# Value products of a sparse attention with the values as the held operand, in a hybrid encoder step on eight cores

## The chip, the cores and the metric

The kernel runs on the eight NeuronCores of one Trainium2 chip. The metric is the device time of the slowest core in microseconds (us). Before the change the median of three runs is 582.6 us (581.57 to 582.97).

## What is computed

One layer of a streaming encoder over 1024 prompt frames and 32 sample frames (the sample has 512 cached frames). Only the part around the change is shown:

```python
scores = where(admissible, indexer_scores(qi, ki, wi), NEG)
_, idx = top_k(scores, topk)                       # 256 keys (prompt), 136 (sample)
logits = einsum('bqhd,bqkhd->bqhk', q, k[idx]) * ATT_DH ** -0.5
p = softmax(logits)                                # 8 heads of 64
out = einsum('bqhk,bqkhd->bqhd', p, v[idx])
mix = concatenate([y_retention, out], -1)          # 512 + 512 columns
x = x + mix @ w_out
x = x + square(relu(rms_norm(x) @ w_up)) @ w_down
y = rms_norm(x)
```

In front of it stand a norm and one wide projection that gives retention queries, keys, values and gates, attention queries, keys and values, and the indexer's inputs.

## The kernel before, in words

Each core owns 128 prompt rows and 4 sample rows and computes their outputs. It also computes the keys and values of all the other rows itself, since cores don't talk to each other. The keys that the indexer did not choose are masked by a large bias, so the attention runs over all 1024 keys (prompt) and 544 keys (sample: 512 cached and 32 new).

The work is one list, `TL`, made by `timeline()`. Every engine walks through the same list and does its part of each item, in that order; an engine that meets a semaphore wait holds back all that stands behind it in its own queue. `product(...)` puts a projection in the list and counts a clock on; `later(n, item)` puts an item behind the n-th product that follows. `settle()` puts what is left at the end.

The attention goes by pairs of heads, `attention(p)` for p = 0 to 3. A pair has four steps i: two heads for the prompt rows (i = 0, 1), two for the sample rows (i = 2, 3). A step has these items:

- `qk`: TensorE makes the scores in two PSUM banks, VectorE adds the bias and takes the row minimum (L1708), ScalarE takes the exponential and its row sum `den` (L1049). The probabilities lie in `pr`, queries on partitions.
- `tr`: TensorE turns four 128x128 blocks of `pr` (a unit; a prompt step has two units, a sample step one of five blocks of 4 rows), through the helper `turn` (L1202) against the identity. ScalarE copies the result rounded to fp32r into `pT` (high part), VectorE writes the rest, turned block less high part (L1719, low part), and behind the last unit of a step it takes the reciprocal of `den` (L1724).
- `pv`: for each key tile two products, high and low part of `pT` held (128x128 or 128x4), the values `[high | low]` moving (128 columns), all added up in one 128x128 block of `O_BANK` (L1379). Then ScalarE scales the right 64 columns with the reciprocal into `y` (heads_out), and VectorE scales and adds the left 64 (L1731). So a head comes out with its rows on partitions.

At the end of the list `("mix", 0)` turns `y` (7 of 8 column blocks, prompt and sample rows apart, 14 turnings) to the form that the output projection takes (`xm`, x_mixed), `("part", b)` for b = 0 to 7 are the output projection over those 7 blocks (L1446, added to x by VectorE L1800), with the last pair of heads between them, and `("mix", 1)` turns the last block, behind which `("O", j)` adds its products (L1455). Items of the last stretch in order: mix 0, kt, ahl, part 0, kt, qk 0, part 1, kt, qk 1, part 2, tr 0 unit 0, part 3, pv 0 unit 0, tr 0 unit 1, part 4, pv 0 unit 1, tr 1 unit 0, qk 2, part 5, pv 1 unit 0, tr 1 unit 1, part 6, pv 1 unit 1, tr 2, qk 3, part 7, pv 2, tr 3, pv 3, mix 1, O 0 to O 3. `kt` turns attention keys, `ahl` splits keys and values in high and low parts (L739, L740 on VectorE).

In pairs 0 to 2, too, `tr` of step 1 stands directly behind `pv` of step 0's second unit, and `tr` of step 2 directly behind `pv` of step 1's second unit. `tr` of step 3 has a projection product between itself and `pv` of step 2, except in pair 3. Ahead of `tr` of step 0 stand: in pair 0 the item `("select", 1)` (five VectorE passes over 4x544, L1577 to L1582), in pair 1 a small product `sm` (L1230), in pair 2 a whole product of 24 matmuls (L1183), in pair 3 `part` 2.

The weights of the last stretch are loaded by SP's queue, and so is x (`x1`, from in_xT_own), which it issues behind the last product of the attention keys.

## Time and profile before

| | |
|---|---|
| median of 3 runs | 582.6 us |
| profiled execution, its own time | 580.73 us |
| span of its slowest core (core 6) | 578.8 us |
| spans of the other cores | 573.4 to 577.4 us |
| TensorE busy | 505.6 us, 87% of the span |
| VectorE busy | 277.3 us, 48% |
| ScalarE busy | 222.9 us, 39% |
| mean granted TensorE clock, core 6 | 0.933 |

The span runs from the first to the last instruction of the core. A matmul's record lasts longer than the time until the next one can start, so what a group of matmuls costs TensorE is read from its start to the start of the group behind it. A group in a timeline can be read that way: start, duration from first start to last end, engine, line, count.

### The profile page before, as it was taken

The numbers are of one execution on the slowest core, as the hardware profiler recorded it, in microseconds if no ns is written. First come the engines' busy times: TensorE is split into PE (matmuls) and PEld (weight loads), VectorE is DVE, ScalarE is ACT, GpSimd is POOL, SyncE is SP. The second block draws the span as 40 slices with busy tenths as digits, with TensorE's granted clock in tenths as the row PEclk, the third lists the DMA queues.
The fourth block names the chain that finished last, engine by engine and source line by source line (L and its number), as shares of the span: only waits on it lengthen the run. The fifth ranks groups of instructions, "written<-read, shape, count | busy, mean of one in ns | idle before, by whom it ended". The sixth has DMA issues, their size and how long they took to land.

```text
span 578.8 us, 10606 instructions; the slowest of 8 cores (573.4 to 578.8 us)
## 1 busy us (share of the span) xinstructions
PE 505.6 (87%) x4023; PEld 456.0 (79%) x4023; DVE 277.3 (48%) x620; ACT 222.9 (39%) x548; POOL 225.3 (39%) x391
## 2 busy tenths in 40 slices
PE   2547988689979796999989999999799999999994
PEld 2334966479969696879768969988587999999994
DVE  1385478999999998433442342114534311100002
ACT  2537556443442523453666454334533311100002
POOL 0463143797996565757734444334300000000000
PEclk9877988787979997999998999999889999999997
DMA  8968210202020220221132120061099789995000
GB/s 246 301 187 260 97 41 35 74 1 83 28 85 2 74 74 0 74 78 47 55 112 76 33 95 1 1 230 55 11 293 327 236 296 353 375 316 207 1 1 38
DMA packets 20834, 70.88 MB, mean 122 GB/s; under 512 B 4232, under 2 KB 11272, under 8 KB 14128
## 3 DMA queue, kind: packets, MB, share of 16 engines
q1 hardware_dynamic: 20784, 70.21, 36.2%
q8 instruction: 32, 0.52, 0.4%
q14 instruction: 18, 0.15, 0.1%
HBM read 68.44 MB, written 1.76 MB: 121 GB/s over the span
## 4 chain that ended last, share of the span: by engine, by line
PE 59%; DVE 26%; issue 5%; ACT 4%; DMA 4%; SPq 1%; POOL 1%; ACTq 0%; DVEq 0%
PE psum L1183 20%; PE psum L1174 20%; DVE mask_bias L1513 6%; DVE mask_bias L1554 6%; PE psum L1202 3%; PE psum L1379 3%; DMA idx_score<-in_xT_other 3%; PE psum L1254 2%; PE psum L1348 2%; PE psum L1446 2%; DVE select_state L1532 2%; DVE select_state L1557 1%; DVE select_state L1559 1%; PE psum L1328 1%; DVE x_split L1622 1%
## 5 line engine op out<-in xcount | busy, mean ns | idle before, releaser
L1183 PE MATMUL psum<-w_split,x_split 128*128 128x256 f32 x1344 | 180.0, 294 | 0.4 <-ACT att_qT L901 0.4
L1183 PEld LDWEIGHTS psum<-w_split,x_split 128*128 128x128 f32 x1344 | 172.2, 200 | 2.8 <-ACT att_qT L901 1.4
L901 ACT ACTIVATE z_tiles<-psum,rms 128x256 f32<-128x256 f32 (+1 forms) x64 | 30.2, 472 | 107.8 <-PE psum L1183 101.1
L728 POOL TENSOR_TENSOR rope_tmp<-z_tiles,sin 128x64 f32<-128x64 f32 (+1 forms) x64 | 22.2, 347 | 97.5 <-ACT z_tiles L901 96.5
L1135 POOL TENSOR_TENSOR w_split<-w_raw,w_split 128x1024 fp32r<-128x1024 f32 (+1 forms) x13 | 47.0, 3613 | 31.8 <-ACT w_split L901 31.4
L1174 PE MATMUL psum<-h,w_late 128*128 128x132 f32 x512 | 58.6, 277 | 0.2
L1174 PEld LDWEIGHTS psum<-h,w_late 128*128 128x128 f32 x512 | 57.9, 190 | 0.8 <-DVE h L1808 0.6
L1174 PE MATMUL psum<-u,w_late 128*128 128x132 f32 x512 | 57.8, 276 | 0.0
L1174 PEld LDWEIGHTS psum<-u,w_late 128*128 128x128 f32 x512 | 57.7, 190 | 0.0
L1183 PE MATMUL psum<-w_split,own_split 128*128 128x256 f32 x336 | 48.0, 304 | 8.5 <-DVE w_split L1628 5.2
L1183 PEld LDWEIGHTS psum<-w_split,own_split 128*128 128x128 f32 x336 | 45.4, 210 | 10.2 <-issue 10.2
L730 POOL TENSOR_TENSOR z_tiles<-z_tiles,cos 128x128 f32<-128x128 f32 (+1 forms) x64 | 33.7, 526 | 5.0
L731 POOL TENSOR_TENSOR z_tiles<-z_tiles,rope_tmp 128x128 f32<-128x128 f32 (+1 forms) x64 | 33.5, 523 | 5.0
L1513 DVE TENSOR_SCALAR_CACHE_REDUCE mask_bias<-heads_out,select_state 128x1024 bf16<-128x1024 bf16 (+1 forms) x34 | 33.4, 1021 | 0.6
L1554 DVE TENSOR_SCALAR_CACHE_REDUCE mask_bias<-heads_out,select_state 128x1024 bf16<-128x1024 uint16 (+1 forms) x32 | 33.4, 1081 | 0.6
L1719 DVE TENSOR_TENSOR att_pT<-psum,att_pT 128x512 fp32r<-128x512 f32 (+2 forms) x32 | 12.9, 425 | 35.9 <-ACT att_pT L901 35.6
L1597 DVE SCALAR_TENSOR_TENSOR u_relu<-psum,rstd_mid 128x264 f32<-128x264 f32 x16 | 6.9, 432 | 46.2 <-PE psum L1174 45.8
L1824 DVE TENSOR_TENSOR x<-psum,x 128x264 f32<-128x264 f32 x4 | 1.7, 432 | 55.9 <-PE psum L1174 55.9
L1379 PE MATMUL psum<-att_v_split,att_pT 128*128 128x128 f32 (+2 forms) x208 | 23.9, 255 | 3.9 <-DVE att_pT L1719 3.9
L739 DVE TENSOR_TENSOR att_k_split<-z_tiles,att_k_split 128x128 fp32r<-128x128 f32 (+1 forms) x39 | 14.2, 363 | 26.8 <-ACT att_v_split L901 26.4
L1379 PEld LDWEIGHTS psum<-att_v_split,att_pT 128*128 128x128 f32 (+2 forms) x208 | 20.3, 150 | 8.5 <-DVE att_pT L1719 4.5
L901 ACT ACTIVATE w_split<-w_raw 128x2048 fp32r<-128x2048 f32 (+1 forms) x14 | 25.4, 1814 | 0.9 <-DMA w_raw<-in_w_chunks 0.9
(220 smaller groups left out, 763.4 us busy)
## 6 DMA issues: line engine op xcount, KB each, us to landing
w_late<-in_w_chunks SPq DMA_DIRECT2D x36, 1024.0 KB, 11.3
w_raw<-in_w_chunks SPq DMA_DIRECT2D x15, 1024.0 KB, 6.0
x_in_more<-in_xT_other SPq DMA_DIRECT2D x5, 512.0 KB, 11.6
heads_out<-in_x_other SPq DMA_DIRECT2D x4, 512.0 KB, 7.2
x_rows<-in_x_other SPq DMA_DIRECT2D x3, 512.0 KB, 6.7
w_raw_more<-in_w_chunks SPq DMA_DIRECT2D x1, 1024.0 KB, 15.2
idx_score<-in_xT_other SPq DMA_DIRECT2D x2, 512.0 KB, 11.8
z_tiles<-in_cache_k_att SPq DMA_DIRECT2D x16, 64.0 KB, 1.8
```

What stands on the lines that cost most here:

```text
L728: eng.tensor_tensor(b[:, :, 0, :], v[:, :, 1, :], tab(s[0], r, heads, half), ALU.mult)
L730: chain(eng.tensor_tensor(flat_d, flat_x, tab(c, r, 2 * heads, half), ALU.mult))
L731: return eng.tensor_tensor(dst, dst, tmp, ALU.add)
L739: eng.tensor_tensor(ks[0:r, n % KS, :, 1, :].bitcast(F32R), z[:, 0, :, :], ks[0:r, n % KS, :, 0, :], ALU.subtract)
L901: return act.activation(out, in_, ACT.Copy, scale=scale)
L1135: pool.tensor_tensor(lo, raw(c)[:, k, 0:w], hi.bitcast(F32), ALU.subtract).then_inc(w_lo_pool, 1)
L1174: ins = pe.matmul(banks[:, b, 0:OWN], w[:, k, b * P:(b + 1) * P], moving(k), start=first and k == 0, stop=last and k == KT - 1)
L1183: ins = pe.matmul(ps[0:r, bank, 0:w], tile_split(t, a, k), halves[:, b, k, 0:w], start=q == 0, stop=q == len(passes) - 1)
L1202: return pe.transpose(out, src, ident[0:r, 0:r])
L1379: ins = pe.matmul(ps[0:M[k], O_BANK, (n % 4) * P:(n % 4 + 1) * P], pT[0:kr, a, 4 * part + j, 0:M[k]], vs[0:kr, p % 2, t, h, :, :].rearrang ...
L1513: ins = dve.tensor_scalar(view(bias, k), view(upper, k), one(t, k).bitcast(F32), float(KMAX - TOPK[k]), op, ALU.add, accum_out=one(cnt, k))
L1554: ins = dve.tensor_scalar(view(bias, k), view(lower, k), one(low_thr, k), one(above, k), ALU.is_ge, ALU.add, accum_out=one(cnt, k))
```

## The change

The probabilities are turned by a matmul instead of a transposition: the block of `pr` is held, and a diagonal matrix with the reciprocals of `den` moves, so the division happens in the turning. VectorE now builds this matrix ahead of each step's first unit (reciprocal, then identity times reciprocal), and TensorE waits for it instead of for the exponential. In `pv` the values are held (128x128) and `pT`, high and low part side by side, moves (256 columns for the prompt, 8 for the sample), one product for each key tile. The head comes out turned in PSUM: partitions 0 to 63 the products with the values' high part, 64 to 127 with their low part; the columns are rows by high and low probabilities. ScalarE copies partitions 64 to 127 to SBUF, VectorE adds 0 to 63, and adds the two halves of the columns into `y` (pairs 0 to 2) or directly into `xm` (pair 3). `mix` turns the four retention blocks only; ScalarE copies the three turned pairs from `y`; `("mix", 1)` is gone.

```diff
@@ timeline()
     settle()
-    tl += [("mix", 1)]
     tl += [("O", j) for j in range(4)]
@@ build()
+        sums, diag = y[:, 1, 544:544 + 2 * P], y[:, :, D - P:]
+        def head_out(item):
+            _, p, i, _ = item
+            k, h = step_of(i)
+            part = slice(h * ATT_D, (h + 1) * ATT_D)
+            if p == PAIRS - 1:
+                return xm[part, 4 + p, QC[k]]
+            first = GROUP + p * M[k]
+            return y[part, k, first:first + M[k]]
+        def pairs_out(k):
+            return y[:, k, GROUP:GROUP + 3 * M[k]].rearrange("p (j c) -> p j c", j=3)
@@ ScalarE, last pv unit of a step
                     act.wait_ge(pv_done, PV[item])
-                    act.wait_ge(recip, n + 1)
-                    o = ps[0:M[k], O_BANK, (n % 4) * P:(n % 4 + 1) * P]
-                    copy(y_head(item), o[:, 64:128], rden[0:M[k], n:n + 1]).then_inc(y_tmp, 1)
+                    m = M[k]
+                    if n:
+                        act.wait_ge(y_att, n)
+                    copy(sums[0:ATT_D, 0:2 * m], ps[ATT_D:P, O_BANK, 0:2 * m]).then_inc(y_tmp, 1)
@@ ScalarE, mix
-                    copy(xm[:, 4:7, 0:P], ps[:, 1, 0:3 * P].rearrange("p (k c) -> p k c", k=3))
-                    copy(xm[:, 4:7, P:OWN], ps[:, 1, 3 * P:3 * P + 3 * OWN_S].rearrange("p (k c) -> p k c", k=3)).then_inc(mix_act, 1)
-                elif kind == "mix":
-                    act.wait_ge(mix_turned, 2)
-                    copy(xm[:, 7, :], turned_bank[:, 0:OWN]).then_inc(mix_act, 1)
+                    act.wait_ge(y_att, STEP[(PAIRS - 1, 0)])
+                    for k in range(2):
+                        ins = copy(xm[:, 4:7, QC[k]], pairs_out(k))
+                    ins.then_inc(mix_act, 1)
@@ TensorE, tr
-                    pe.wait_ge(exp_done, n + 1)
+                    pe.wait_ge(diag_done, n + 1)
...
-                        ins = turn(turned_bank[0:kr, j * M[k]:(j + 1) * M[k]], pr[0:M[k], n % 2, a:a + kr], M[k])
+                        ins = pe.matmul(turned_bank[0:kr, j * M[k]:(j + 1) * M[k]], pr[0:M[k], n % 2, a:a + kr],
+                                        diag[0:M[k], n % 2, 0:M[k]], start=True, stop=True)
@@ TensorE, pv
-                        for a in range(2):
-                            ins = pe.matmul(ps[0:M[k], O_BANK, (n % 4) * P:(n % 4 + 1) * P], pT[0:kr, a, 4 * part + j, 0:M[k]],
-                                            vs[0:kr, p % 2, t, h, :, :].rearrange("p a d -> p (a d)"),
...
+                        ins = pe.matmul(ps[:, O_BANK, 0:2 * M[k]].rearrange("p (a c) -> p a c", a=2),
+                                        vs[0:kr, p % 2, t, h, :, :].rearrange("p a d -> p (a d)"),
+                                        pT[0:kr, :, 4 * part + j, 0:M[k]],
+                                        start=part == 0 and j == 0, stop=part == halves(i) - 1 and j == len(tiles) - 1)
@@ TensorE, mix and O
-                        pe.wait_ge(y_att, STEP[(PAIRS - 1, 0)])
...
-                        for f in range(4, 7):
...
-                    else:
-                        pe.wait_ge(y_att, len(STEP))
-                        turn(turned_bank[:, 0:P], y[:, 0, 7 * P:], P)
-                        ins = turn(turned_bank[:, P:OWN], y[0:OWN_S, 1, 7 * P:], OWN_S)
...
-                    pe.wait_ge(mix_act, 2)
+                    pe.wait_ge(y_att, len(STEP))
@@ VectorE, tr
+                    if item[3] == 0:
+                        dve.wait_ge(exp_done, n + 1)
+                        chain(dve.reciprocal(rden[0:M[k], n:n + 1], den[0:M[k], n:n + 1]))
+                        if n >= 2:
+                            was = STEP_LIST[n - 2]
+                            dve.wait_ge(p_turned, P_UNIT[("tr",) + was + (halves(was[1]) - 1,)])
+                        dve.tensor_scalar(diag[0:M[k], n % 2, 0:M[k]], con("ident", M[k])[:, 0:M[k]], rden[0:M[k], n:n + 1], None,
+                                          ALU.mult).then_inc(diag_done, 1)
                     dve.wait_ge(p_hi, P_UNIT[item])
...
-                    if item[3] == halves(item[2]) - 1:
-                        dve.wait_ge(exp_done, n + 1)
-                        dve.reciprocal(rden[0:M[k], n:n + 1], den[0:M[k], n:n + 1]).then_inc(recip, 1)
@@ VectorE, last pv unit of a step
                     dve.wait_ge(y_tmp, n + 1)
-                    o = ps[0:M[k], O_BANK, (n % 4) * P:(n % 4) * P + 64]
-                    dve.scalar_tensor_tensor(y_head(item), o, rden[0:M[k], n:n + 1], y_head(item),
-                                             ALU.mult, ALU.add).then_inc(y_att, 1)
+                    m = M[k]
+                    part = sums[0:ATT_D, 0:2 * m]
+                    chain(dve.tensor_tensor(part, ps[0:ATT_D, O_BANK, 0:2 * m], part, ALU.add))
+                    dve.tensor_tensor(head_out(item), part[:, 0:m], part[:, m:2 * m], ALU.add).then_inc(y_att, 1)
@@ VectorE, mix and O
-                elif kind == "mix":
-                    dve.wait_ge(mix_turned, 2)
-                    dve.memset(ones[:, :], 1.0).then_inc(ones_set, 1)
...
+                    if j == 0:
+                        dve.memset(ones[:, :], 1.0).then_inc(ones_set, 1)
```

`chain(...)` makes VectorE wait for the end of the instruction that it wraps before it goes on.

## Rows read from the trace of the kernel before

**Rows 1.** The page: busy time of the engines; the chain that ended last, by engine.
```profile
PE 505.6 (87%) x4023; PEld 456.0 (79%) x4023; DVE 277.3 (48%) x620; ACT 222.9 (39%) x548; POOL 225.3 (39%) x391
...
PE 59%; DVE 26%; issue 5%; ACT 4%; DMA 4%; SPq 1%; POOL 1%; ACTq 0%; DVEq 0%
```

**Rows 2.** Windows: stretch, us, each engine's busy us (instructions), TensorE clock, DMA share.
```profile
350.00:400.00 50.00, 50.00 (x424) 46.18 (x424) 11.06 (x44) 18.30 (x55) 18.57 (x49) 1.00 0.21 75
```

**Rows 3.** Timeline of TensorE in pair 2: start, us, engine, line, operation, count.
```profile
355.21 3.12 PE L1183 MATMUL psum<-w_split,x_split 128*128 128x256 f32 x24
358.16 1.01 PE L1379 MATMUL psum<-att_v_split,att_pT 128*128 128x128 f32 x8
359.01 0.62 PE L1202 MATMUL psum<-consts,att_probs 128*128 128x128 f32 x4
359.39 0.75 PE L1348 MATMUL psum<-att_kT,att_qT 128*4 128x512 f32 x4
...
368.51 0.43 PE L1202 MATMUL psum<-consts,att_probs 4*128 4x4 f32 x5
368.87 0.67 PE L1348 MATMUL psum<-att_kT,att_qT 128*4 128x512 f32 x4
...
372.55 0.84 PE L1379 MATMUL psum<-att_v_split,att_pT 128*4 128x128 f32 x10
373.33 0.49 PE L1316 MATMUL psum<-z_tiles,ret_k_weighted 128*128 128x128 f32 x2
```

**Rows 4.** Timeline of ScalarE and VectorE behind the second of these groups.
```profile
359.21 0.31 ACT L901 ACTIVATE heads_out<-psum,att_rden 128x64 f32<-128x64 f32 x1 [0.37 <-PE psum L1379]
...
359.56 0.28 DVE L1731 SCALAR_TENSOR_TENSOR heads_out<-psum,att_rden,heads_out 128x64 f32<-128x64 f32 x1 [2.62 <-ACT heads_out L901]
```

**Rows 5.** Groups by form, 224 to 450 us: line, operation, shape, count | busy, mean ns.
```profile
L901 ACT ACTIVATE att_kT<-psum 128x256 fp32r<-128x256 f32 x36 | 12.3, 375 | 9.0 <-PE psum L1328 9.0
...
L1806 DVE TENSOR_TENSOR x<-psum,x 128x264 f32<-128x264 f32 x1 | 0.4, 433 | 0.9 <-PE psum L1455 0.9
...
L1751 DVE SCALAR_TENSOR_TENSOR att_probs<-att_probs,psum 128x128 f32<-128x128 f32 x4 | 1.1, 266 | 0.0
```

**Rows 6.** The reciprocal's tile: instructions, ns min/median/max, first and last start.
```profile
L1724 DVE RECIPROCAL att_rden<-att_den x16: 139/146/155, 239.4 to 446.3; 128x1 f32<-128x1 f32 x8, 4x1 f32<-4x1 f32 x8
```

**Rows 7.** Timeline, pair 0: VectorE's last pass of the selection; the first turning.
```profile
233.97 0.59 DVE L1582 TENSOR_SCALAR mask_bias<-heads_out 4x544 bf16<-4x544 f32 x1
...
233.15 0.60 PE L1202 MATMUL psum<-consts,att_probs 128*128 128x128 f32 x4
```

**Rows 8.** Timeline, pair 1: VectorE's mask of step 1; the first turning.
```profile
291.98 1.23 DVE L1708 CUSTOM_DVE_ANT_0 att_probs<-psum,mask_bias 128x1024 f32<-128x1024 f32 x1 [1.29 <-PE psum L1348]
...
292.87 0.66 PE L1202 MATMUL psum<-consts,att_probs 128*128 128x128 f32 x4
```

**Rows 9.** Timeline of the last stretch, pair 3.
```profile
414.87 3.75 PE L1202 MATMUL psum<-consts,heads_out 128*128 128x128 f32 x14 [0.30 <-ACT z_tiles L901]
...
423.94 0.30 DVE L1800 TENSOR_TENSOR x<-psum,x 128x132 f32<-128x132 f32 x1 [3.57 <-DMA x<-in_xT_own]
...
433.02 1.74 PE L1446 MATMUL psum<-x_mixed,w_late 128*128 128x132 f32 x14
...
434.65 1.11 PE L1379 MATMUL psum<-att_v_split,att_pT 128*128 128x128 f32 x8
...
446.56 0.85 PE L1379 MATMUL psum<-att_v_split,att_pT 128*4 128x128 f32 x10 [0.73 <-DVE att_pT L1719]
...
448.96 2.07 PE L1455 MATMUL psum<-x_mixed,w_late 128*128 128x132 f32 x16 [0.37 <-ACT x_mixed L901]
```

**Rows 10.** Windows of four us (columns as in Rows 2): stretches at either clock.
```profile
308.00:312.00 4.00, 4.00 (x29) 3.61 (x29) 2.37 (x7) 3.55 (x8) 2.77 (x3) 0.77 0.01 4
...
412.00:416.00 4.00, 1.75 (x10) 1.19 (x10) 2.02 (x7) 2.76 (x10) 2.09 (x6) 0.99 0.00 0
416.00:420.00 4.00, 3.40 (x14) 2.26 (x14) 1.66 (x5) 1.23 (x6) 1.05 (x3) 0.50 0.14 41
```

25 lines of the change are left out of this document (8 added, 17 removed).

## The prediction

> **What bounds the kernel now.** I read the page first, then the windows, then the timeline of TensorE, then what VectorE and ScalarE do between two of TensorE's groups. On the page the reader is to see that TensorE is busy for 87% of the span and holds 59% of the chain that ended last; VectorE's 26% is the selection before 226 us, which the change doesn't touch [rows 1]. In pair 2 TensorE has no idle time at all, at full clock, while VectorE is busy for 11 of 50 us [rows 2]. So from 228 us on, TensorE is the queue that sets the end: what makes it wait is lost one for one, and what VectorE or ScalarE does beside it is free only until TensorE asks for it. Attention is woven between projection products, and today TensorE asks late: the turning waits for an exponential that is long done.
>
> **TensorE's own work.** A group costs what passes from its start to the start of the next. Four turnings take 359.39 − 359.01 = 0.38 us; a prompt unit of eight value products 359.01 − 358.16 = 0.85; a projection of 24 fp32r matmuls with 256 columns 358.16 − 355.21 = 2.95, so 0.123 each [rows 3]. A sample unit's five turnings take 0.36, its ten value products 0.78 [rows 3].
> - Turning becomes a plain fp32 matmul. The trace shows those as two instructions each: part 4 has 7 matmuls in the code and x14 in the record, 434.65 − 433.02 = 1.63 us, 0.116 an instruction at 132 columns [rows 9]. Four blocks are then 8 × 0.116 = 0.93, 0.55 more a prompt unit; bounds: 0 (as a turning) and 8 × 0.123 − 0.38 = +0.6, at the slot of a 256-column instruction. A sample unit has ten small instructions where there were five of 0.072: +0.36; bounds 0 and 10 × 0.116 − 0.36 = +0.8.
> - A prompt unit of value products is four matmuls of 256 columns: 4 × 0.123 = 0.49 against 0.85, −0.36. Bounds: −0.43, if the held 128 columns alone set the pace as today (0.106 each), and 0, if columns do (the same number of them moves). I take the first row, as it has this very shape. A sample unit is five products with 128 columns held, taken as 0.10 each: −0.27; bounds −0.4 and 0.
> - Pairs 0 to 2 have 12 prompt and 6 sample units: 12 × (0.55 − 0.36) + 6 × (0.36 − 0.27) = 2.3 + 0.5 = **+2.8 us**.
>
> The Trainium skill's page "TensorE: Matmul & The Clock Gate" (Terms) says that for FP32 the transpose mode is four times as fast. By that rule four turned blocks as matmuls would be 4 × 0.38 = 1.52 us in place of 0.93, and the 16 prompt units together 9.4 us slower than my sum says. The factor in the rows is 0.93 / 0.38 = 2.4.
>
> **The new wait.** This is the main term. VectorE builds the diagonal matrix in its `tr` item, so behind all that stands ahead of it in its queue. For step 1 that is the end of step 0's value products (VectorE's `pv` item), for step 2 the end of step 1's. And on TensorE those turnings follow the value products directly. So TensorE issues the last value product, waits until it has landed, until ScalarE has copied it, until VectorE has added twice and then made the matrix. Behind it wait the scores of the sample step, the next products, and every engine that reads them. From the start S of the value unit:
> - products issued at S + 0.49, last one landed at S + 0.69 (a record outlasts the slot: a projection's 3.12 against 2.95 [rows 3]). ScalarE's copy begins 0.04 later (358.16 + 1.01 = 359.17 to 359.21 [rows 3, 4]) and takes about 0.38, the row of a 256-column copy out of PSUM [rows 5]: S + 1.11.
> - VectorE's first sum, 256 columns with PSUM: 0.43 [rows 5], 0.04 after the copy (359.52 to 359.56 [rows 4]): S + 1.58. The second, 128 columns, 0.27 [rows 5], overlapped for its last 0.07 by the reciprocal, 0.15 [rows 6]: S + 1.97. The matrix, 128 columns, 0.27, then 0.05 to TensorE: about S + 2.31.
> - TensorE was free at S + 0.49, so it waits **1.82 us**. For step 2, whose matrix is 4x4 (I take 0.14, like the 4-row reciprocal [rows 6]), it is **1.68 us**.
> Bounds for one such wait: 1.3 (each of the four operations at the smallest row, 0.31, 0.28, 0.15, 0.15) and 2.4 (ScalarE 0.5, 0.4 for each sum, 0.3 for the matrix, a queue in ScalarE with a `z_tiles` copy of 0.4 ahead). Not zero, as nothing stands between the two items on TensorE. Pairs 0 to 2: 3 × (1.82 + 1.68) = **+10.5 us**. Step 3 of these pairs has a whole product of 2.95 us between, longer than the wait, so nothing.
>
> The first turning of a pair waits where VectorE is late. Pair 0: the last pass of the selection ends at 234.56 [rows 7]; with 0.1 for what is left of the reciprocal, 0.27 and 0.05 the matrix is there at 235.0, and the turning stood at 233.15: **+1.85**. Pair 1: the mask ends at 293.21 [rows 8], so the matrix at 293.65 against a turning at 292.87: **+0.8**. Pair 2: a product covers it, nothing. Bounds for both: 0.5 less, 1 more. The sum for pairs 0 to 2 is 10.5 + 2.65 + 2.8 = **+15.9 us**.
>
> **The last stretch.** `mix` turns 8 blocks in place of 14, about 1.6 of its 3.75 us [rows 9]. But the first addition to x waits for x, which lands at 423.94 and is issued by SP behind the last attention product, not by `mix` [rows 9]; VectorE's mask of the first step stands behind it. So of the 1.6 us the chain keeps some 0.95. From there I carried TensorE's queue through the items in order:
> - −0.95 for the start. +0.85 as the first turning waits for the matrix, which stands behind VectorE's addition of part 2 (0.30 [rows 9]) and takes 0.15 + 0.27 + 0.05; 0.4 of it comes back, as the value products had to wait for `pT` before.
> - four prompt units at 0.55 − 0.36: +0.8. Two waits as above: +1.82 + 1.68. The third, before step 3's turning, now is not covered, as part 7 stands ahead of the value products: with 4 rows in all operations 1.15. Sample units +0.1 and +0.3 (the last is a pure chain).
> - the end: from the start of the last value unit to the first O product 448.96 − 446.56 = 2.4 us today [rows 9], through ScalarE, VectorE, two turnings, a copy. Now value products 0.65, copy and two sums with 4 rows 0.5, 0.1 to TensorE: 1.25, so −1.15.
> Sum −0.95 + 0.85 − 0.4 + 0.8 + 3.5 + 1.15 + 0.4 − 1.15 = **+4.2 us**. Bounds +1 and +6. Weight transfers are prefetched here and end before the kernel does, so a later start does not make them late. The memset of `ones` moves into a free moment of VectorE, ahead of the first O sum, and costs 0.1 at most.
>
> **The clock.** After a hole in TensorE's work the granted clock fell to its low level: 4 us with 1.75 us busy stand before the stretch at 0.50, and another window, in pair 1, has 0.77 over 4 us [rows 10]. That is 4 × 0.23 = 0.9 us of work lost up to the window's end, where the low stretch is not yet over; I take 1.6 for a whole one. The change makes seven or more holes of 1.7 to 1.9 us, most of them among small instructions. I put in one more low stretch, **+1.6 us**; bounds 0 and six of them.
>
> **Sum.** 15.9 + 4.2 + 1.6 = +21.7 us on the profiled execution's 580.7 (1.9 of which lies around its span): 602.4. That execution is 1.9 us below the median of the runs shown, half of which I add: 603.
>
> **Rivals.**
> - *The waits are absorbed in part.* While TensorE waits, ScalarE, POOL and VectorE catch up, and small idle spots later in pairs 0 and 1 vanish. They are few (pair 2 has none [rows 2]), and most of them are themselves at the end of a chain that starts with the late turning. Worth −6 to −10: 593 to 597.
> - *More low-clock stretches*, one after nearly each pair of waits, 4 to 6 in place of one: +5 to +8, 608 to 611. For it speaks that in pair 1 the clock falls already today [rows 10], against it that ordinary products follow each hole.
> - *Faster.* The matrix is ready in time, because the landing, copy and two sums fit beside what TensorE still has to issue; that needs them done 0.5 us after S, in place of 2.3. Then the change is worth 16 × −0.36 for value products, −1.15 at the end and −0.95 at the start, against +8.8 for the prompt turnings if they cost what I take, or about 0 at their lower bound: −7.9 and +0.9, thus 575 to 583 us, of which I take 575. It decides from the point where the four operations together take under 0.2 us more than the unit; the rows give 1.3 at least.
> - *The rule on FP32 turning*: another 9.4 us, 612. The two-instruction form of the plain matmul in the rows speaks against it.
>
> **How the numbers follow.** Forecast with its own range 598 to 608: 0.58. Absorbed in part: 0.19. More low clock: 0.15. Faster 0.04, and 0.01 for no change. The rule on FP32: 0.03. The range 592 to 611 leaves out the fast case, the upper part of the low-clock case and the page's rule, with the tail of the absorbed one. About 0.3% is what a measurement of this kernel can tell from no change, so faster 0.04, same 0.01, slower 0.95.
>
> **What would show it.** In the profile after: the turning's group on TensorE (the line of the new matmul) is preceded by idle time with VectorE's matrix as releaser, 16 steps with some 1.7 to 1.9 us in about eight of them, 14 to 17 us in total; a prompt unit's turning is x8 and takes about 0.93; a value unit is x4 and 0.49; from the last value unit to the first O product 1.25 us. The stretch from the last product of attention keys to the first O product grows by about 4 us. It would be wrong if that idle time were under 8 us, if turnings were x4, if the idle time were there but later idle spots were gone by the same amount, or if the low clock took more than 5 us beyond today's.

## The result and the profile after

The changed kernel takes 622.5 us (621.4 to 623.2), the kernel before in the same session 582.8: 1.067 times as long, 95% interval 1.063 to 1.071, or **39.7 us slower**. Forecast were 603 us and a range of 592 to 611. The sign was right and the size was not. (In this and all later comparisons runs in which one die was disturbed are left out; the profiled execution of the kernel with the matrix made earlier is such a one, so its stretches are read but not its span.)

The page of the changed kernel: busy time, TensorE's granted clock in 40 slices, the chain that ended last, and the new turning's group (count | busy, mean ns | idle time just before it).

```profile
span 620.8 us, 10634 instructions; the slowest of 8 cores (608.8 to 620.8 us)
...
PE 529.3 (85%) x4015; PEld 478.2 (77%) x4015; DVE 288.9 (47%) x652; ACT 222.8 (36%) x547; POOL 220.9 (36%) x391
...
PEclk9778988679899979899977998799878699999998
...
PE 59%; DVE 26%; issue 5%; ACT 5%; DMA 3%; POOL 1%; SPq 1%; ACTq 0%; DVEq 0%
...
L1368 PE MATMUL psum<-heads_out,att_probs 128*128 128x128 f32 (+2 forms) x208 | 30.1, 280 | 19.0 <-DVE heads_out L1720 19.0
```

The new wait is in the last row: 19.0 us of idle time ahead of the turnings, all of it released by the matrix of line 1720. The chain's shares are nearly those of [rows 1], and that is a warning: TensorE holds 59% of the chain whether it works at full clock or at half. The 19 us are less than half of the loss, and the rest is in no row by a name. So I cut out the stage that the change touches, from the first scores product of pair 0 to the first O product, in windows (columns as in [rows 2]: stretch, busy us and count of each engine, TensorE's granted clock, DMA share, GB/s). Of the kernel after:

```profile
217.00:490.00 273.00, 236.68 (x1718) 209.86 (x1717) 102.39 (x298) 108.88 (x297) 97.48 (x198) 0.90 0.23 79
```

and of the kernel before:

```profile
218.30:449.00 230.70, 213.78 (x1727) 189.19 (x1726) 90.44 (x261) 108.92 (x298) 100.39 (x198) 0.96 0.28 93
```

The stage takes 42.3 us more, and the span 42.0. Nothing outside it matters. TensorE is busy for 23 us more at 0.90 of its clock in place of 0.96. To split this I took the stage in windows of 2 us and put down, for each, 2 us less its busy time as idle, its busy time times (1 − granted clock) as lost to the low clock, and the rest as work, which is what the same instructions take at full clock. The three add up to the stage:

```
us                            stage    idle   lost to   work at      time at
                                              low clock full clock   low clock
slowest core      before      230.7    16.9     7.1      206.7        17.0
                  after       273.0    36.3    25.0      211.6        57.2
                  difference  +42.3   +19.4   +17.9       +4.9       +40.2
mean of 8 cores   before      228.7    14.5     7.6      206.6        17.1
mean of 6 cores   after       266.6    34.4    19.8      212.4        44.9
```

Cores 4 and 5 are left out of the mean after: outside their low stretches up to 293 us they were granted 0.81, which is a loss of another kind.

Three terms, then: idle time, which is the wait; work, which is the turning less what the value products save; and **17.9 us of clock**, where the forecast had 1.6. What these look like in the trace is seen around the waits of pair 0. TensorE, ScalarE and VectorE at step 1 (start us, us, engine line op, count, idle before it and its releaser):

```profile
243.07 0.74 PE L1387 MATMUL psum<-att_pT,att_v_split 128*128 128x256 f32 x4 [0.19 <-DVE att_pT L1726]
243.85 0.38 ACT L909 ACTIVATE heads_out<-psum 64x256 f32<-64x256 f32 x1 [0.51 <-PE psum L1387]
244.27 0.42 DVE L1736 TENSOR_TENSOR heads_out<-psum,heads_out 64x256 f32<-64x256 f32 x1 [1.25 <-ACT heads_out L909]
244.72 0.42 DVE L1737 TENSOR_TENSOR heads_out<-heads_out 64x128 f32<-64x128 f32 x1
245.06 0.15 DVE L1716 RECIPROCAL att_rden<-att_den 128x1 f32<-128x1 f32 x1
245.24 0.35 DVE L1720 TENSOR_SCALAR heads_out<-consts,att_rden 128x128 f32<-128x128 f32 x1
245.65 1.16 PE L1368 MATMUL psum<-heads_out,att_probs 128*128 128x128 f32 x8 [1.83 <-DVE heads_out L1720]
...
256.35 1.20 PE L1368 MATMUL psum<-heads_out,att_probs 4*128 4x4 f32 x10 [1.67 <-DVE heads_out L1720]
```

Read it down: value products, ScalarE's copy, two sums, reciprocal, matrix, turning. Each starts as the one before ends, on three engines in turn, and TensorE stands for 1.83 us. The second wait, at step 2, is the last row, 1.67 us. Windows of the kernel after around that one, and in pair 1:

```profile
252.00:256.00 4.00, 1.95 (x13) 1.12 (x11) 2.58 (x5) 2.15 (x8) 3.30 (x1) 1.00 0.00 0
256.00:260.00 4.00, 3.65 (x34) 2.47 (x34) 1.21 (x6) 1.29 (x5) 0.00 (x0) 0.85 0.02 4
260.00:264.00 4.00, 4.00 (x19) 3.96 (x20) 0.60 (x4) 2.02 (x3) 0.00 (x0) 0.50 0.79 271
312.00:316.00 4.00, 2.37 (x13) 2.10 (x12) 1.06 (x4) 0.38 (x1) 0.08 (x1) 0.67 0.02 4
316.00:320.00 4.00, 4.00 (x27) 2.05 (x25) 1.32 (x3) 2.27 (x4) 0.00 (x0) 0.50 0.00 0
```

From 252 to 256 TensorE is busy for half of the time at full clock. Then the column PEclk falls, and from 260 to 264, where TensorE has work without a gap, it runs at 0.50, the 1.2 GHz level: 4 us busy do 2 us of work. [Rows 10] show the same pattern in the kernel before. In the 2-us windows of the whole stage it has 3 such low stretches, the kernel after has 10 (near 226, 258, 312, 326, 382, 394, 446, 470, 480 and 486 us), some 2.5 us lost in each.

Where do the ten begin? The other turnings with a wait of their own, TensorE alone, pairs 1 to 3, with the end of the stage, where [rows 9] answers:

```profile
304.96 1.16 PE L1368 MATMUL psum<-heads_out,att_probs 128*128 128x128 f32 x8 [0.72 <-DVE heads_out L1720]
...
314.15 2.08 PE L1368 MATMUL psum<-heads_out,att_probs 128*128 128x128 f32 x8 [1.63 <-DVE heads_out L1720]
...
326.37 1.47 PE L1368 MATMUL psum<-heads_out,att_probs 4*128 4x4 f32 x10 [1.88 <-DVE heads_out L1720]
...
381.68 2.08 PE L1368 MATMUL psum<-heads_out,att_probs 128*128 128x128 f32 x8 [1.97 <-DVE heads_out L1720]
...
395.00 1.80 PE L1368 MATMUL psum<-heads_out,att_probs 4*128 4x4 f32 x10 [1.94 <-DVE heads_out L1720]
...
469.41 1.19 PE L1368 MATMUL psum<-heads_out,att_probs 128*128 128x128 f32 x8 [1.63 <-DVE heads_out L1720]
...
479.62 1.23 PE L1368 MATMUL psum<-heads_out,att_probs 4*128 4x4 f32 x10 [1.68 <-DVE heads_out L1720]
...
486.17 1.20 PE L1368 MATMUL psum<-heads_out,att_probs 4*128 4x4 f32 x10 [0.97 <-DVE heads_out L1720]
...
488.11 1.29 PE L1387 MATMUL psum<-att_pT,att_v_split 128*128 128x8 f32 x5 [0.73 <-DVE att_pT L1726]
490.04 3.89 PE L1454 MATMUL psum<-x_mixed,w_late 128*128 128x132 f32 x16 [0.65 <-DVE x_mixed L1737]
```

Eight of the ten low stretches begin at such a turning, within 2.5 us of its start: 256.35, 314.15, 326.37, 381.68, 395.00, 469.41, 479.62 and 486.17. At 314.15 the clock had fallen already while TensorE stood idle (0.85 over 312 to 314 us, in which it was busy for 0.52). Seven of the eight holes are of 1.63 to 1.97 us, the last is of 0.97. The same eight instructions took 1.16 us at 304.96 and 2.08 at 314.15 and 381.68. Four waits had no low stretch behind them, the 0.72 above, one of 0.78 ahead of 461.24, and two in pair 0 (2.29 us ahead of 236.04, 1.83 ahead of 245.65), so the length of the hole alone doesn't decide.

My theory after this reading: the in-order wait makes holes of about 2 us among small instructions, and after such holes TensorE's clock is set to its low level, so that each pair of waits is paid for nearly twice. The rivals: the new plain fp32 matmuls themselves lower the clock, or the turning costs far more than its rows, or the clock of this chip was low in that session.

### The profile page after: what moved, and what is told of

Same layout as the page of the kernel before. It is cut to its first block, busy times and chain, and to the rows that moved or that the text cites. A ratio compares the mean times of both kernels' runs of the same rounds, so it can differ in the third digit from the quotient of the medians.

```text
span 620.8 us, 10634 instructions; the slowest of 8 cores (608.8 to 620.8 us)
## 1 busy us (share of the span) xinstructions
PE 529.3 (85%) x4015; PEld 478.2 (77%) x4015; DVE 288.9 (47%) x652; ACT 222.8 (36%) x547; POOL 220.9 (36%) x391
## 4 chain that ended last, share of the span: by engine, by line
PE 59%; DVE 26%; issue 5%; ACT 5%; DMA 3%; POOL 1%; SPq 1%; ACTq 0%; DVEq 0%
PE psum L1182 19%; PE psum L1191 19%; DVE mask_bias L1512 5%; DVE mask_bias L1553 5%; PE psum L1368 4%; PE psum L1445 3%; DMA idx_score<-in_xT_other 3%; PE psum L1356 2%; PE psum L1387 2%; PE psum L1262 2%; DVE select_state L1531 2%; DVE select_state L1556 2%; PE psum L1210 1%; DVE select_state L1558 1%; DVE x_split L1621 1%
## 5 line engine op out<-in xcount | busy, mean ns | idle before, releaser
L1191 PE MATMUL psum<-w_split,x_split 128*128 128x256 f32 x1344 | 184.6, 299 | 0.4 <-ACT att_qT L909 0.4
L1191 PEld LDWEIGHTS psum<-w_split,x_split 128*128 128x128 f32 x1344 | 176.7, 205 | 2.4 <-ACT att_qT L909 1.4
L736 POOL TENSOR_TENSOR rope_tmp<-z_tiles,sin 128x64 f32<-128x64 f32 (+1 forms) x64 | 21.1, 329 | 128.9 <-ACT z_tiles L909 127.8
L1368 PE MATMUL psum<-heads_out,att_probs 128*128 128x128 f32 (+2 forms) x208 | 30.1, 280 | 19.0 <-DVE heads_out L1720 19.0
L1368 PEld LDWEIGHTS psum<-heads_out,att_probs 128*128 128x128 f32 (+2 forms) x208 | 27.1, 201 | 22.1 <-DVE heads_out L1720 21.6
L739 POOL TENSOR_TENSOR z_tiles<-z_tiles,rope_tmp 128x128 f32<-128x128 f32 (+1 forms) x64 | 35.0, 547 | 5.0
L738 POOL TENSOR_TENSOR z_tiles<-z_tiles,cos 128x128 f32<-128x128 f32 (+1 forms) x64 | 31.2, 488 | 5.0
L1356 PE MATMUL psum<-att_kT,att_qT 128*128 128x512 f32 (+2 forms) x64 | 19.5, 437 | 10.3 <-DVE att_low L1707 7.9
L1057 ACT ACTIVATE att_probs<-att_probs,att_low 128x1024 f32<-128x1024 f32 (+1 forms) x16 | 15.2, 949 | 31.3 <-DVE att_low L1707 31.3
## 6 DMA issues: line engine op xcount, KB each, us to landing
x_in_more<-in_xT_other SPq DMA_DIRECT2D x5, 512.0 KB, 11.6
idx_score<-in_xT_other SPq DMA_DIRECT2D x2, 512.0 KB, 11.7
```

What stands on the lines that cost most here:

```text
L736: eng.tensor_tensor(b[:, :, 0, :], v[:, :, 1, :], tab(s[0], r, heads, half), ALU.mult)
L738: chain(eng.tensor_tensor(flat_d, flat_x, tab(c, r, 2 * heads, half), ALU.mult))
L739: return eng.tensor_tensor(dst, dst, tmp, ALU.add)
L1191: ins = pe.matmul(ps[0:r, bank, 0:w], tile_split(t, a, k), halves[:, b, k, 0:w], start=q == 0, stop=q == len(passes) - 1)
L1356: ins = pe.matmul(scores[0:M[k], a:b], qaT[:, part, 2 * p + h, QC[k]], kT[:, h, BASE[k] + a:BASE[k] + b], start=part == 0, stop=part == 1)
L1368: ins = pe.matmul(turned_bank[0:kr, j * M[k]:(j + 1) * M[k]], pr[0:M[k], n % 2, a:a + kr], diag[0:M[k], n % 2, 0:M[k]], start=True, stop=True)
```

## The experiments

They ran on three chips of the same kind, on which the kernel before takes 592.5 to 594.6 us; "the first chip" is the one of the two kernels above, whose number isn't known. The 11 us are in the stretch after attention, where TensorE is dense. The kernel before on the first chip:

```profile
480.00:500.00 20.00, 20.00 (x180) 20.00 (x179) 2.16 (x5) 2.13 (x5) 0.00 (x0) 1.00 1.00 371
```

and on one of the others, the stage of attention in the first row and the dense stretch in the second:

```profile
216.60:451.70 235.10, 216.01 (x1727) 190.99 (x1726) 92.69 (x267) 108.95 (x298) 99.76 (x198) 0.95 0.26 92
480.00:500.00 20.00, 20.00 (x150) 20.00 (x150) 2.16 (x5) 2.00 (x5) 0.00 (x0) 0.81 0.78 286
```

150 instructions at a granted clock of 0.81 against 180 at 1.00; from the end of the stage to the end of the span it is 140.6 us in place of 129.8, and 140 to 144 for every kernel there (152.0 and 153.5 on two cores of the kernel with the matrix made earlier). Attention is hardly touched. So each kernel is compared with the kernel before on its own chip, as a ratio. A figure with a sign, as +9.4, is that ratio on 592.8 us; one without is the median that was measured. Four expectations give a kernel's time in microseconds (matrix earlier, holes filled, wait alone, fp32 turning alone). They count from the 582.6 us of the first chip, so 10.2 us have to be added to them here. "Mean" below is over the eight cores of the profiled execution.

**Both kernels again, side by side.** No edit.

> The kernel before, unchanged, so that its trace stands beside those of the others on the same chip. All theories: ratio 1.00, between the first scores and the first O product about 207 us of TensorE work at full clock, 13 to 17 us idle, 7 to 8 us lost to the low clock.

> The changed kernel, unchanged, on the same chip as the others. Theory (holes at the turnings and the low clock behind them): 35 to 41 us over the kernel before; idle time in the stretch up by 16 to 20 us, low-clock loss up by 12 to 18 us, work up by 5 us. Rival (the low clock belonged to the chip of the first comparison): ratio near 1.045, as with the filled holes, the loss to low clock as before.

Measured: the kernel before against itself 0.9996 [0.9966, 1.0027]; the changed kernel 1.0681 [1.0632, 1.0730], 633.1 us, +40.3. Means of the stage: before 230.3 = 16.4 idle + 7.6 lost + 206.4 work; after 265.2 = 33.5 + 19.2 + 212.5. The mean loss to the clock grew by 11.6 us, just under the 12 to 18 expected; on the slowest cores it grew from 9.7 to 24.9. That the low clock belonged to one chip or one session falls. These two are the base for the rows below.

**The matrix made earlier.** The reciprocal and the matrix move out of the turning's own item on VectorE. `make_diag` holds the same four statements.

```diff
+                    if item[2] == 1:
+                        make_diag(n - 1)
...
-                    if item[3] == 0:
-                        dve.wait_ge(exp_done, n + 1)
-                        chain(dve.reciprocal(rden[0:M[k], n:n + 1], den[0:M[k], n:n + 1]))
...
-                        dve.tensor_scalar(diag[0:M[k], n % 2, 0:M[k]], con("ident", M[k])[:, 0:M[k]], rden[0:M[k], n:n + 1], None,
...
+                    if i < 3:
+                        make_diag(n + 1)
```

> The changed kernel, but VectorE makes the diagonal matrix of a step before it waits for the head of the step before (step 0's: behind the mask of step 1). All products are those of the changed kernel. Theory (holes on TensorE at the turnings, and the low clock behind each of them, make nearly all of the loss): the idle time ahead of the new turnings falls from 19 us to under 5, the low-clock time between 226 us and the first O product falls from 58 us to about 16 to 25, and the kernel takes 585 to 592 us, the rest being TensorE's added work. Rival (the new matmuls themselves, or their operands, bring the clock down): idle time goes, the low clock stays, 600 to 606 us.

Measured: 603.8 us, 1.0158 [1.0105, 1.0211], +9.4. The turning's group:

```profile
L1368 PE MATMUL psum<-heads_out,att_probs 128*128 128x128 f32 (+2 forms) x208 | 26.8, 261 | 1.9 <-DVE heads_out L1607 1.6
```

The same 208 instructions, with 1.9 us of idle time in place of 19.0. Means: idle 16.2, lost 9.0, work 212.2. The work is that of the changed kernel, and idle time and clock are nearly those of the kernel before. One moved item on VectorE takes back 31 of 40 us, of which only 17 are idle time. Low clock by the new kind of matmul falls with it as the main cause, as all 208 are here. The +9.4 lie at the upper end of what was expected; they are 5.8 of work, 1.4 of clock and what the cores' means don't show.

**Work in the holes.** The strongest test of the clock: the wait stays, and TensorE does products that nobody reads before it, ahead of the waits of steps 1 and 2, and of step 3 in the last pair. It issues 14, of 256 columns.

```diff
+                    t_free(pe, item)
+                    if part == 0 and (i in (1, 2) or (p == 3 and i == 3)):
+                        for _ in range(FILL):
...
                     pe.wait_ge(diag_done, n + 1)
-                    t_free(pe, item)
```

> The changed kernel, with 14 more fp32r matmuls of 256 columns (1.7 us) on TensorE, whose result nobody reads, ahead of the wait for the matrix at steps 1 and 2 of each pair and at step 3 of pair 3. They fit into the wait. Theory (the idle holes bring the clock down): waits end at the same times, the clock stays high in most places, 603 to 609 us, 14 to 19 below the changed kernel. Rival (the clock falls for another reason, or because of more work in all): 622 us or more. If low clock costs nothing on the path: 622 too, but with the clock high in the trace.

Measured: 620.7 us, 1.0454 [1.0409, 1.0499], +26.9: by the ratios 13.5 us below the changed kernel, although it does more and waits for the same. TensorE at step 1 of pair 0 in this kernel:

```profile
244.26 0.74 PE L1392 MATMUL psum<-att_pT,att_v_split 128*128 128x256 f32 x4 [0.19 <-DVE att_pT L1731]
244.84 1.83 PE L1367 MATMUL psum<-att_v_split 128*128 128x256 f32 x14
246.87 1.16 PE L1373 MATMUL psum<-heads_out,att_probs 128*128 128x128 f32 x8 [0.20 <-DVE heads_out L1725]
```

The turning starts 2.61 us after the value products, as it did (2.58). The windows of the same stretches as above:

```profile
256.00:260.00 4.00, 3.99 (x44) 3.12 (x42) 1.92 (x7) 0.53 (x3) 0.54 (x1) 1.00 0.02 4
260.00:264.00 4.00, 4.00 (x37) 3.63 (x29) 0.70 (x6) 3.08 (x5) 0.00 (x0) 1.00 0.61 211
312.00:316.00 4.00, 3.94 (x40) 2.78 (x39) 1.72 (x6) 0.87 (x2) 0.00 (x0) 1.00 0.00 0
316.00:320.00 4.00, 3.69 (x32) 3.49 (x30) 0.20 (x1) 3.97 (x8) 0.00 (x0) 1.00 0.72 266
```

Where the changed kernel has 0.85, 0.50, 0.67 and 0.50, this one has 1.00 four times. Means against the changed kernel: lost 6.8 for 19.2, idle 20.4 for 33.5, work 228.6 for 212.5. The idle time only became other work, with some 3 us too much of it; the gain is the clock. The measured gain of 13.5 us is just under the 14 to 19 I expected. On the slowest cores, which set the time, the loss to the clock fell from 24.9 to 7.6, 17.3 less, while idle time fell by 12.6 and work rose by 16.6; the fillers cost 4 us more than the idle time that they took.

**Half of that** (7 in place of 14), to see whether it takes a full hole to bring the clock down.

```diff
-FILL = 14
+FILL = 7
```

> As the kernel with filled holes, but 7 unread products in place of 14, so each of the holes keeps about 1 us. Theory (the clock follows how much TensorE stands idle, so shorter holes bring fewer low stretches): loss to the low clock, as a mean over the cores, between the 7 us of the filled and the 19 to 22 us of the changed kernel, work 220 us, idle 26 us, 22 to 32 us over the kernel before. Rival (any hole at these places brings the clock down, whatever its length): loss to the low clock as in the changed kernel, 19 us or more, 35 us and more over the kernel before.

Measured: 624.0 us, 1.0542 [1.0496, 1.0589], +32.1, at the upper end of the 22 to 32 expected. Means: lost 9.4 (4.8 to 13.4 on the single cores), idle 26.4, work 220.8. Half of the work brings back (19.2 − 9.4) / (19.2 − 6.8), about four fifths of the clock. So the clock doesn't follow the idle time in proportion: with holes of 0.8 to 1.6 us left, the holes cost little more than themselves in the mean.

**The wait alone,** in the kernel before: no matrix, no fp32 turning, but before the first turnings of steps 1 and 2 TensorE waits until VectorE has finished the head of the step before (L1731 there). That makes eight waits, of 0.77 to 0.89 us in the slowest core's rows.

```diff
+                    if part == 0 and i in (1, 2):
+                        pe.wait_ge(y_att, n)
```

> The kernel before, in which TensorE's turning of steps 1 and 2 of each pair also waits for the head of the step before it. Instructions are the same; only eight holes of about 1.1 to 1.3 us (landing, ScalarE 0.31, VectorE 0.28) are added. Theory (holes cost their own length and bring low-clock stretches): 8 x 1.0 = 8 us for the holes and 3 to 12 us for the clock, 593 to 603 us, with new low-clock stretches in pairs 0, 1 and 3. Rival (a hole costs its length alone, the clock falls only by the new products): 589 to 592 us with the low-clock time of before (16 us).

Measured: 604.8 us, 1.0192 [1.0149, 1.0235], +11.4. Two windows in pair 0:

```profile
246.00:250.00 4.00, 2.48 (x20) 1.72 (x18) 2.02 (x4) 1.94 (x7) 3.19 (x1) 1.00 0.00 0
250.00:254.00 4.00, 4.00 (x33) 2.02 (x32) 1.00 (x5) 1.69 (x7) 0.00 (x0) 0.59 0.15 23
```

and the same windows of the kernel before, run again:

```profile
246.00:250.00 4.00, 3.24 (x27) 2.38 (x26) 2.17 (x4) 2.58 (x11) 3.33 (x1) 1.00 0.00 0
250.00:254.00 4.00, 4.00 (x45) 2.98 (x44) 1.37 (x7) 2.93 (x7) 0.00 (x0) 1.00 0.31 92
```

TensorE has 0.76 us more of idle time and then, in a kernel with transpositions only, the low level, where the kernel before stays at 1.00. Another low stretch is new at the end of the stage (458 to 460.3 us at 0.71), and the one near 310 us, which both kernels have, is longer here. Means: idle +4.6, lost +3.0, work +0.4 against the kernel before; on the slowest core 13.8 us lost for 9.7. Holes lower the clock without any of the new matmuls, but fewer than in the change: this wait has no matrix in its chain, and step 3 of the last pair has none.

**The fp32 turning alone,** in the kernel before, with no wait: 208 instructions for 104.

```diff
-                        ins = turn(turned_bank[0:kr, j * M[k]:(j + 1) * M[k]], pr[0:M[k], n % 2, a:a + kr], M[k])
+                        ins = pe.matmul(turned_bank[0:kr, j * M[k]:(j + 1) * M[k]], pr[0:M[k], n % 2, a:a + kr],
+                                        ident[0:M[k], 0:M[k]], start=True, stop=True)
```

> The kernel before, with the turning of the probabilities as a plain fp32 matmul against the identity, without the division and without a new wait. It prices TensorE's added work in the turning alone. From the trace after: a prompt unit of 8 instructions 0.89 to 0.91 us against 0.38, a sample unit of 10 about 1.13 against 0.36. Theory: 16 x 0.52 + 8 x 0.77 = 14.5 us at most, less what was hidden in waits for pT, so 592 to 598 us, clock as before. Rival (the new matmuls bring the clock down): over 603 us with low-clock stretches where the kernel before has none. The prediction's term would be 16 x 0.55 + 8 x 0.36 = 11.7 us.

Measured: 608.5 us, 1.0252 [1.0197, 1.0307], +14.9. The turnings by form (count | busy, mean ns | idle before):

```profile
L1360 PE MATMUL psum<-consts,att_probs 128*128 128x128 f32 x128 | 17.6, 280 | 0.0
L1360 PE MATMUL psum<-consts,att_probs 4*128 4x4 f32 x64 | 8.4, 251 | 0.0
L1360 PE MATMUL psum<-consts,att_probs 4*32 4x4 f32 x16 | 1.8, 180 | 0.0
```

No wait ahead of any. Means: work +13.5, lost +0.9, idle −1.3. The loss to the clock is uneven: 11.6 to 12.6 us on four cores, 4.9 on the other four, where every core of the kernel before has 7 to 10. So moving work about shifts on which core the clock falls, even without a new wait, and 2.9 of the slowest core's +15 us of stage are clock. So the step that the forecast took from rows of another shape is sound in size, and the clock is not its doing in the mean. It also shows that the turning is dear: all that the value products save doesn't pay for it.

**The value products alone:** the changed kernel with transpositions for turning, without the matrix and the division.

```diff
-                    pe.wait_ge(diag_done, n + 1)
+                    pe.wait_ge(exp_done, n + 1)
...
-                        ins = pe.matmul(turned_bank[0:kr, j * M[k]:(j + 1) * M[k]], pr[0:M[k], n % 2, a:a + kr],
-                                        diag[0:M[k], n % 2, 0:M[k]], start=True, stop=True)
+                        ins = turn(turned_bank[0:kr, j * M[k]:(j + 1) * M[k]], pr[0:M[k], n % 2, a:a + kr], M[k])
```

> The changed kernel with the turning of the kernel before (transpositions, no wait for the matrix), so the division by the sum of the exponentials is left out and VectorE makes no matrix. What is left of the change: values held, ScalarE's copy and VectorE's two sums, the shorter mix and the shorter end. Theory: TensorE's work in the stretch is 8 us less than in the kernel before (4.9 more in the changed kernel less the 13.0 that the plain matmul turning costs), idle and low clock as before: 7 to 10 us faster than the kernel before, ratio 0.983 to 0.988. Rival (the new head chain and the held values bring waits or the low clock of their own): ratio 1.00 or above.

Measured: 586.0 us, 0.9871 [0.9820, 0.9922], −7.6. Means: work 198.0, thus −8.4, lost +0.3, idle −0.3. This is the whole gain of the change's idea, and the most that a kernel with a division could keep of it. The next three ask whether one can.

**Division at the end.** On top of the last kernel: a product of ones with the diagonal matrix puts 1/sum into 64 rows of PSUM, and VectorE multiplies the turned head by it.

```diff
+                    if part == halves(i) - 1:
+                        pe.wait_ge(diag_done, n + 1)
+                        ins = pe.matmul(ps[0:ATT_D, O_BANK, 256:256 + M[k]], ones_sb[0:M[k], :], diag[0:M[k], n % 2, 0:M[k]], start=True, stop=True)
...
+                    chain(dve.tensor_tensor(part[:, 0:m], part[:, 0:m], part[:, m:2 * m], ALU.add))
+                    dve.tensor_tensor(head_out(item), part[:, 0:m], ps[0:ATT_D, O_BANK, 256:256 + m], ALU.mult).then_inc(y_att, 1)
```

> A version meant to beat both: values held as in the changed kernel, transpositions as in the kernel before, and the division done on the turned head: a product of ones and the diagonal matrix spreads the reciprocals over 64 partitions behind the last value product, and VectorE multiplies by it after its two sums. Theory: the 8 us of work that the new value products save, less about 3.5 us for 16 small fp32 products; the matrix is made behind the low part of the first unit, so TensorE waits little for it: ratio 0.988 to 0.996. Rival (the longer head chain, three VectorE operations and a copy, delays what waits for the heads): ratio 1.00 to 1.01.

Measured: 592.2 us, 0.9989 [0.9965, 1.0014], short of the 0.988 to 0.996 expected. Means over the kernel without division: work +5.5, idle +1.8. The sixteen extra products take back most of the 7.6 us.

**Division of the rows.** VectorE multiplies the probabilities in place before they are turned, ahead of the item that would be late.

```diff
+            def divide(n):
...
+                dve.tensor_scalar(pr[0:m, n % 2, 0:w], pr[0:m, n % 2, 0:w], rden[0:m, n:n + 1], None, ALU.mult).then_inc(diag_done, 1)
...
+                    if i < 3:
+                        divide(n + 1)
```

> A version meant to beat both: values held as in the changed kernel, transpositions as in the kernel before, and VectorE divides the rows of probabilities in place (128x1024 or 4x544) ahead of the turning: step 0's ahead of the mask of step 1, the others before it waits for the head of the step before. TensorE has no product for the division. Theory: TensorE's work is that of the version without a division (198 us in the stretch, against 206.5 before), the 16 added VectorE passes of about 1.2 and 0.7 us lie beside it, a hole of some 0.3 to 1 us each in pairs 0, 1 and 3 is left: 3 to 7 us faster than before, ratio 0.988 to 0.995. Rival (VectorE's queue becomes late for the masks and the low parts, and TensorE waits): idle up by more than 5 us, ratio 1.00 or above.

Measured: 592.6 us, 0.9980 [0.9958, 1.0002], short of the 0.988 to 0.995 expected. Work is 7.1 below the kernel before, idle time 4.7 above it. Division on VectorE, POOL's conversion of weights and the turning that waits, in pair 1:

```profile
293.07 0.75 DVE L1604 TENSOR_SCALAR att_probs<-att_probs,att_rden 128x1024 f32<-128x1024 f32 x1
...
298.88 3.39 POOL L1143 TENSOR_TENSOR w_split<-w_raw,w_split 128x1024 fp32r<-128x1024 f32 x1 [7.00 <-ACT w_split L909]
300.77 2.06 DVE L1604 TENSOR_SCALAR att_probs<-att_probs,att_rden 128x1024 f32<-128x1024 f32 x1
302.88 0.69 PE L1210 MATMUL psum<-consts,att_probs 128*128 128x128 f32 x4 [1.43 <-DVE att_probs L1604]
```

The same instruction took 0.75 us and then 2.06: it started while POOL's was running (298.88 + 3.39 = 302.27) and ended 0.56 us behind it, and TensorE stood for 1.43 us.

**The same, earlier in VectorE's queue:** step 1's ahead of step 0's first low part, step 2's ahead of step 1's second.

```diff
+                    if item[2:] in ((0, 0), (1, 1)):
+                        divide(n + 1)
...
-                    if i < 3:
+                    if i == 2:
```

> As the kernel with divided rows, but VectorE divides the rows of step 1 ahead of its first low part of step 0, and those of step 2 ahead of the second low part of step 1, so neither stands behind other work when TensorE asks for them. Step 3's stay where they were. Theory: idle time falls from a mean of 21 us to about 17 us, work stays at 199 us, so 6 to 9 us faster than the kernel before, ratio 0.985 to 0.991. Rival (the time of the divided version went to something else than its place in VectorE's queue, for example the low parts that now come later): ratio 0.995 or above.

Measured: 591.7 us, 0.9986 [0.9966, 1.0006]. The expected gain isn't there. Means: work 198.4, idle 20.9 (21.1 without the move, about 17 expected), lost 9.3 (6.9 without the move). In pair 0:

```profile
245.44 3.32 POOL L1143 TENSOR_TENSOR w_split<-w_raw,w_split 128x1024 fp32r<-128x1024 f32 x1 [1.85 <-ACT w_split L909]
246.65 2.40 DVE L1604 TENSOR_SCALAR att_probs<-att_probs,att_rden 4x544 f32<-4x544 f32 x1
248.98 0.67 DVE L1728 TENSOR_TENSOR att_pT<-psum,att_pT 128x512 fp32r<-128x512 f32 x1
249.70 1.22 PE L1386 MATMUL psum<-att_pT,att_v_split 128*128 128x256 f32 x4 [3.26 <-DVE att_pT L1728]
```

A division of 4 rows, 0.49 us elsewhere, took 2.40 behind POOL's instruction, the low part of step 1 stood behind it, and TensorE waited for 3.26 us. Without the move the same division stood behind the same POOL instruction and took 1.66, but the low part was ahead of it and TensorE waited twice, for 0.93 and 1.02. In pair 1 the move did what it should: the division of step 1 took 0.75 where it had taken 2.06. So one wait went and another grew. No kernel that divides is faster than the kernel before by more than a measurement can tell.

## Why the prediction was wrong

By its own steps, the slowest core of the first chip unless told otherwise:

- **That TensorE sets the end and nothing covers a hole in it** held: the stage grew by 42.3 us and the span by 42.0. The rival that the waits are absorbed in part falls: 19.0 us of new waits, and idle time rose by 19.4.
- **The new waits** were right in place and size. Steps 1 and 2 of pair 0: 1.83 and 1.67 for the 1.82 and 1.68 forecast. By stretch of the trace: pair 0 5.8 (1.85 + 1.82 + 1.68 = 5.35), pair 1 4.2 (4.3), pair 2 3.9 (3.5), the last 5.1 (0.85 + 1.82 + 1.68 + 1.15 = 5.5), in all 19.0 for 18.65. The first turning of pair 0 waited for 2.29 where I had 1.85, so the near hit of the total is in part luck: pairs 0 and 2 have 0.4 more each and the last stretch 0.4 less. In the chain two terms were off and made each other good: from value products to turning it was 2.58 us and not 2.31, since the second sum took 0.42 and the matrix 0.35, where I had 0.27 for each; but the idle time of the row starts only where the value products' record ends (0.74 us) and not at their slot of 0.49, so a part of each wait is counted as busy time.
- **TensorE's own work** came to +4.9 (+6.1 in the mean of the pair run later), where the terms give 2.8 + 0.8 + 0.4 − 0.95 = 3.05. A prompt turning x8 took 0.89 as forecast (0.93), a value unit 0.49 as forecast. A sample turning took 1.13 for its ten (256.35 to 257.48), 0.11 each and not 0.072: a plain fp32 instruction with 4 columns costs as much as one with 128. I had taken the slot of today's small transposition, and named 0.8 as the bound; it is that bound, 0.77 in place of 0.36, eight times, +3.3. The turnings alone cost +13.5 (16 × 0.55 + 8 × 0.36 = 11.7 forecast), and value products with the shorter `mix` −8.4 (16 × 0.36 + 8 × 0.27 + 0.95 = 8.9).
- **The clock** is the step that failed. It stood at +1.6 with six stretches of 1.6 us, 9.6, as its upper bound, and took 17.9 (12.2 in the mean of six cores; on the other chip 11.6 in the mean of the cores and 15.2 on the slowest): seven stretches more, not one, and some 2.5 us each, not 1.6. Both factors were wrong. For the number, the text itself counted seven or more holes among small instructions, and had [rows 10] for what follows such a hole; it set one, because ordinary products follow each. They do, and they then run at 0.50: the window 260 to 264 is busy for all of its 4 us at the low level. For the size, I read a low stretch up to the end of a window in which it wasn't over. That the waits and not the new instructions do it is shown three times: the holes filled (lost 19.2 to 6.8), the wait moved out of the way (19.2 to 9.0), and the wait alone in a kernel with transpositions (+3.0, +4.1 on the slowest core).
- **The end** was right in form and missed in size by the same cause: from the last value unit to the first O product 490.04 − 488.11 = 1.93 us, at the low clock, for 1.25; today's is 2.4 [rows 9].
- **The rival with more low clock** named the mechanism and had a chance of 0.15. It was capped at 4 to 6 stretches and 611 us, because its price was the 1.6 of the forecast. With 7 × 2.5 it gives 602.4 − 1.6 + 17.5 = 618; of the rest to 623 about 2 us each are work and idle time. The condition set at the end, that more than 5 us of low clock beyond today's would prove the forecast wrong, is met.
- **The fast rival** needed the four operations of the chain within 0.2 us of the value unit; they took 2.58 − 0.49 = 2.1 more than it. With them out of the way (the matrix made early) the kernel is still 9.4 us slower, as the turning costs +13.5 and not 8.8 or nothing.
- **The Trainium skill's factor for FP32** falls as a price here: four blocks took 0.89 us as plain matmuls and 0.38 as transpositions, 2.3 times and not the four of the Trainium skill's "TensorE: Matmul & The Clock Gate" (Terms). The turning alone would then have cost 16 × (1.52 − 0.38) = 18 us on the prompt units, and it cost 13.5 with the sample units in it.

So of the 42.3 us of the stage, 17.1 of idle time, 3.05 of work and 1.6 of clock were forecast, and 19.4, 4.9 and 17.9 came. **What stays open:** the eight cores run the same program with nearly the same holes, and in the changed kernel they spend between 29 and 57 us at the low clock. Which hole brings it down on which core, and why the two first holes of pair 0 did not on this one, I can't say from these traces. Nor was the third way to a fast kernel tried, a division where no POOL instruction runs beside it.

## What to carry to other kernels

An in-order engine that waits for the far end of a chain pays for the whole chain, copy, sums and all (here 1.8 us for a matrix of 0.35), so look first at what stands ahead of the new operand in the other engine's queue: one item moved on VectorE was worth 31 us. On TensorE, price a hole twice, once as idle time and once as what the low clock takes from the work behind it; the column of the granted clock in the windows behind a hole of that length in the trace of before has the price, read to the end of the low stretch. And when one form of work is moved to TensorE to free another engine, price the small units by the new instruction's own floor, not by the old one's.

## What the hardware showed beyond that

- A hole doesn't have to be long. Seven of 1.6 to 2.0 us and one of 0.97, with small instructions around them, stood at the start of stretches of some 3 to 7 us at 0.50, and one of 0.77 did in the kernel with the wait alone. Others of the same lengths had no such stretch behind them. With half of each filled, 9.4 us were lost in the stage, against 7.6 in the kernel before.
- An fp32 matmul is two recorded instructions and about 0.22 us for 128 columns or for 4: eight in 0.89 us, ten in 1.13.
- VectorE's division, with source and result in SBUF, waits out POOL's instruction: 0.75 us became 2.06 and 0.49 became 2.40, each ending 0.3 to 0.6 us after POOL's. Not every pass does: a low part, which reads PSUM, began at 299.98 beside the same POOL instruction of pair 1 and took its usual 0.68. The Trainium skill's page "SBUF — State Buffer" (SBUF: two separate sides) describes this as an exclusive lock on a shared port pair that the later one waits for in full; the two rows of the division agree with it, but for some 0.2 us that each is shorter than a full run behind POOL's end.
- With all cores in dense products one chip granted 1.00 and the others 0.81, 150 instructions in 20 us for 180. The Trainium skill's page "TensorE: Matmul & The Clock Gate" (Part 1: The HAM clock gate) tells of a limiter that sets a whole die to 13/16 once three of its cores do dense matmuls. 0.81 is that ratio, but the chip with 1.00 under the same load didn't show it there. In the changed kernel that chip showed it on two cores of a die: from 165 to 226 us cores 4 and 5 had 0.81, cores 6 and 7 had 0.94 and 0.92.
